# The second block's values begin 64 bytes behind the weights modulo 256, in place of 192

### Which function is being tuned?

```python
h = jnp.concatenate([meta, x], axis=1)              # 16 + 256 tokens
hn = rms_norm(h, norm_mix_g)
proj = hn @ w_in                                    # 2048 -> 6 * 2048
u, gb_in, gc_in, v_in, ga_lin, gbr_lin = jnp.split(proj, splits, axis=-1)
pooled = causal_multiscale_pool(u)
y_a = jnp.einsum("blgc,gcd->blgd", pooled, pool_w).reshape(b, -1, POOL_WIDTH) * pool_scale
y_b = (gb_in * causal_depthwise_conv(gc_in * v_in, conv_w)) @ conv_out_w
g_a, g_b = jnp.split(jax.nn.sigmoid(jnp.concatenate([ga_lin, gbr_lin], -1) + b_gate), 2, -1)
h = h + (g_a * y_a + g_b * y_b) @ w_o
hn = rms_norm(h, norm_ffn_g)
gate, up = jnp.split(hn @ w_gate_up, 2, axis=-1)    # 2048 -> 2 * 5632
h = h + (jax.nn.silu(gate) * up) @ w_down
return rms_norm(h, norm_final_g)[:, N_META:]
```

### What does the change do?

One constant moves:

```diff
-WEIGHTS_AT, ONE_AT, TWO_AT = 64, 64, 0
+WEIGHTS_AT, ONE_AT, TWO_AT = 64, 64, 128
```

### What does the profiler show before the change?

The page is one execution under the profiler, slowest core; times in us unless marked ns, Lnnn a source line. Parts: engine busy times, 40 slices in busy tenths (PEclk is TensorE's granted clock), DMA queues, the critical chain, the costliest instruction groups (busy, mean ns, idle before and its releaser), DMA issues.

```text
span 3310.8 us, 52153 instructions
## 1 busy us (share of the span) xinstructions
PE 3206.1 (97%) x21958; PEld 2801.9 (85%) x21958; DVE 1671.6 (50%) x2688; ACT 1360.2 (41%) x2179; POOL 174.5 (5%) x252
## 2 busy tenths in 40 slices
PE   6999999979999999998899999999999999999998
PEld 2788888864568799887469999999999999999998
DVE  2322233476662354445775765565555655555444
ACT  3422323344442354334454443444444444444343
POOL 3000000011001001000201000000000000000000
PEclk9999999989999899999899999999999999999999
DMA  9633222237752446332426455555555555555554
GB/s 376 233 122 115 92 96 89 82 112 272 271 193 100 167 141 208 129 132 98 173 73 211 159 179 185 189 185 193 194 194 187 172 196 192 195 194 193 195 192 159
DMA packets 152826, 566.09 MB, mean 171 GB/s; under 512 B 17520, under 2 KB 17648, under 8 KB 151440
## 3 DMA queue, kind: packets, MB, share of 16 engines
q1 hardware_dynamic: 146160, 529.52, 46.3%
q0 software_dynamic: 6432, 33.23, 2.9%
HBM read 550.10 MB, written 12.58 MB: 170 GB/s over the span
## 4 chain that ended last, share of the span: by engine, by line
PE 92%; DVE 3%; DMA 2%; issue 1%; ACT 1%; POOL 1%; SPq 0%; POOLq 0%; DVEq 0%; ACTq 0%
PE ps L793 20%; PE ps L795 20%; PE ps L794 20%; PE ps L782 7%; PE ps L784 7%; PE ps L783 7%; PE ps L703 2%; PE ps L915 2%; PE ps L878 1%; PE ps L901 1%; DMA sb_raw<-in_stream 1%; PE ps L869 1%; PE ps L894 1%; PE ps L710 1%; POOL sb_scr L1766 1%
## 5 line engine op out<-in xcount | busy, mean ns | idle before, releaser
L1337 DVE TENSOR_TENSOR sb_wlo<-sb_raw,sb_whi 128x1024 fp32r<-128x1024 f32 (+1 forms) x808 | 984.5, 1219 | 1262.9 <-ACT sb_whi L987 1261.8
L987 ACT ACTIVATE sb_whi<-sb_raw 128x1024 fp32r<-128x1024 f32 x812 | 853.6, 1052 | 1068.6 <-PE ps L795 841.7
L793 PE MATMUL ps<-sb_hn_hi,sb_whi 128*128 128x256 f32 (+4 forms) x2944 | 821.5, 279 | 4.8 <-DVE sb_hn_lo L1409 4.1
L795 PE MATMUL ps<-sb_hn_hi,sb_wlo 128*128 128x256 f32 (+4 forms) x2944 | 820.5, 279 | 0.0
L794 PE MATMUL ps<-sb_hn_lo,sb_whi 128*128 128x256 f32 (+4 forms) x2944 | 820.4, 279 | 0.0
L793 PEld LDWEIGHTS ps<-sb_hn_hi,sb_whi 128*128 128x128 f32 x2944 | 555.1, 189 | 5.6 <-DVE sb_hn_lo L1409 4.4
L794 PEld LDWEIGHTS ps<-sb_hn_lo,sb_whi 128*128 128x128 f32 x2944 | 555.7, 189 | 0.0
L795 PEld LDWEIGHTS ps<-sb_hn_hi,sb_wlo 128*128 128x128 f32 x2944 | 555.4, 189 | 0.0
L784 PE MATMUL ps<-sb_whi,sb_lo 128*128 128x512 f32 (+1 forms) x968 | 374.9, 387 | 0.0
L782 PE MATMUL ps<-sb_whi,sb_hi 128*128 128x512 f32 x896 | 354.5, 396 | 0.0
L783 PE MATMUL ps<-sb_wlo,sb_hi 128*128 128x512 f32 x896 | 349.2, 390 | 0.0
(11 more groups left out here) (273 smaller groups left out, 4048.1 us busy)
## 6 DMA issues: line engine op xcount, KB each, us to landing
sb_raw<-in_stream SPq DMA_DIRECT2D x896, 512.0 KB, 4.2
sb_T<-in_stream SPq DMA_DIRECT2D x47, 512.0 KB, 9.3
sb_lo_f<-in_stream SPq DMA_DIRECT2D x33, 512.0 KB, 6.1
sb_wlo_f<-in_stream SPq DMA_DIRECT2D x16, 512.0 KB, 6.1
sb_raw<-in_stream SPq DMA_DIRECT2D x18, 384.0 KB, 2.9
sb_T<-in_x POOLq DMA_DIRECT2D x1, 4096.0 KB, 18.3
z_scratch<-sb_scr POOLq DMA_DIRECT2D x16, 256.0 KB, 2.6
sb_zb<-z_scratch POOLq DMA_DIRECT2D x16, 256.0 KB, 2.9
```

The source lines that it names most:

```text
L793: PE.matmul(o, whi[:, s, w], xh, start=k == 0, stop=False)
L795: mm = PE.matmul(o, wlo[:, s, w], xh, start=False, stop=k == g.kt - 1)
L987: AC.activation(whi[:, s, 0:width], raw_of(n)[:, 0:width], ACT.Copy).then_inc(*hi.up((g.id, c)))
L1337: VE.tensor_tensor(wlo[:, s, 0:width], raw_of(n)[:, 0:width], whi[:, s, 0:width].bitcast(F32), ALU.subtract).then_inc(*lo.up((g.id, c)))
```

### How fast was the old version?

| | before |
|---|---|
| time, median of 3 runs | 3309.53 us (3305.07 to 3340.12) |
| profiled execution, its time | 3312.15 us |
| its span | 3310.8 us |
| TensorE matmul busy (share of the span) | 3206.1 us (97%) |
| TensorE weight load busy | 2801.9 us (85%) |
| VectorE busy | 1671.6 us (50%) |
| ScalarE busy | 1360.2 us (41%) |
| GpSimd busy | 174.5 us (5%) |
| share of TensorE in the chain that ended last | 92% |
| mean granted TensorE clock | 0.983 of full speed |

### What was predicted before the run?

TensorE's matmul pace was taken to bound the second block. Products of 256 columns staying at 113.2 ns and 258-column and longer ones regaining at most 10 us summed to -10 to 0 us: 3312 us, range 3280 to 3360.

### Did it help?

The edit cost 0.96% of the run time.

The kernel after takes 3352.07 us (median of 10 executions, 3345.78 to 3354.45); in the same session the kernel before takes 3316.64 us. The ratio is 1.0096, with an interval of 1.007 to 1.0122: about 1% slower.

What follows compares the result with a forecast made beforehand.

Steps and rivals of the forecast that it cites:

- likeliest case: Second block's matmuls: 256-column products stay at 113.2 ns, 258-column ones keep most of their cost; sum -10 to 0 us.
- the class with the most weight (0.51): Whole kernel: a time within 1% of the kernel before, chance 0.51.
- the rival that was given for a loss (64 behind collides, 3355 us): Second block: 64 behind collides with weight loads as 128 seems to, 46 us; slower by over 1% had chance 0.35.
- TensorE's pace alone can move the end.: Second block: TensorE is busy for all 200 us of its feed-forward stretch, one matmul per 113.2 ns; no instruction changes.
- The first block's 512 columns at 0 behind and 256 columns at 192 behind fit one line: Both blocks: 219.4 ns and 113.2 ns a matmul fit 0.415 ns a column plus 7.0 ns fixed; both positions equally good.
- 272 columns at 128 behind cost 4.2 ns more than the line, other odd starts as much.: 272-column matmuls: 124.0 ns against 119.8 by the line; starts between 0 and 192 cost 4 to 5 ns.
- 64 behind is as good as 0 and 192, so the sum is -10 to 0 us.: Second block: 9600 products and 768 of the convolution stay at 113.2 ns if unread position 64 is equally good.
- 258 columns might regain 4.5 ns each.: Second block: 258-column and longer products, moved from 184 to 56 behind and similar, regain at most 4.5 ns each, 10 us.
- The strongest way to slower: 10,368 x 4.4 ns = 46 us.: Second block: 64 behind collides with weight loads, giving 3355 us; slower by over 1% had chance 0.35.
- A position has one pace.: Matmuls of both blocks: each start behind the weights was read as having a single pace, as 113.2 ns at 192.

### Why was the prediction right in its range and wrong in its likeliest case?

The kernel took 3352.07 us against 3316.64 before. The main cause of the measured outcome: with the second block's values 64 bytes behind the weights modulo 256, most of its matmuls of 256 columns go one per 117.8 ns in place of 113.3, without any wait. In the profiled executions that is 28.0 us in the feed-forward part (6336 matmuls x 4.45 ns = 28.2) and 10.1 us in the mixing part ahead of it, less 2.7 in the last product of that, which went the other way. With less in all that lies ahead (2.4) and more in the final norm (0.7), that makes the 33.7 us between the spans. Moving the weights and the first block along, so that the distance is 192 again, gave 3312.4 us against 3313.2 for the kernel before. With the normed values alone put back to 192, their gate and up products went one per 113.3 ns again, and the down products, still at 64, one per 117.7.

That the outcome lies within 1%, the class with the most weight (0.51), is luck. The ratio is 1.0096 with an interval to 1.0122, and what happened is the rival that was given for a loss (64 behind collides, 3355 us), not the likeliest case. The range held because its upper end, 3360 us, took that rival in.

- *TensorE's pace alone can move the end.* Right. Matmul busy time grew by 33.9 us and the span by 33.7, with every other engine's within 0.7 us.
- *The first block's 512 columns at 0 behind and 256 columns at 192 behind fit one line, 0.415 ns a column plus 7.0 ns, so 0 and 192 cost the same.* The line was misread. The stretch of 190 us counted 866 matmuls, but 56 of them were transposes of 128 columns, and the rest have the roles exchanged (the weights stream and the values are loaded). In a stretch without either, the first block's 512 columns go one per 226.7 ns, and 226.7/512 and 113.3/256 are both 0.443 ns a column: no fixed term. That the two positions look alike held, for the shorter of the paces at 192.
- *272 columns at 128 behind cost 4.2 ns more than the line, other odd starts as much.* By their starts the pace is 126.7 ns, as some of the 121 matmuls counted in 15 us lapped the window's edges; against 272 x 0.443 = 120.5 that is 6.2 ns more. The sign was right, but not the reading by position alone: at 0 behind, where the change puts them, they still take 125.3 ns.
- *64 behind is as good as 0 and 192, so the sum is -10 to 0 us.* This step failed. It read two good positions as evidence on a third, and so put the cost of 64 at nothing. In the feed-forward part the matmuls at 64 went one per 117.8 ns in place of 113.3, which is 28.0 us. With 34 waits put into that part, the stretches behind them came to the short pace in 23 cases at 192 and in none at 64.
- *258 columns might regain 4.5 ns each.* They went from 120.0 to 119.3 ns in most of their stretches, 0.7 ns each.
- *The strongest way to slower: 10,368 x 4.4 ns = 46 us.* This is what came. The price per matmul was right (4.45 ns), the count too high: some 9,100 matmuls went from the short pace to the long one, and some 770 the other way. That it is the weight loads with which 64 collides was not shown.
- *A position has one pace.* This was taken for granted, and it does not hold. With the normed values alone moved, to 64 or back to 192, the pace changed with the operand from one matmul to the next. But with breaks put in, one tile at one position went at 113.2 ns before a 2.56 us wait and at 117.6 after it. A wait is not needed for it either: in the kernel before two groups of 192 products, both at 192 and with no idle time of over 0.05 us between them, went at 117.8 and at 113.3 ns, products of 258 columns lying between. The pace follows from the distance to the weights together with a condition that such events change. That would also explain how 40 executions of the kernel before fall into two groups about 29 us apart, close to the 28 us that the feed-forward part's 6336 matmuls are worth; this is argued, as none of the longer ones was profiled.

The lines behind the second point, of the kernel before: the transposes between 310 and 500 us, then the first and the last start of six steps of 512 columns in 1.36 us.

```profile
L826 PE MATMUL ps<-sb_const,sb_scr 128*128 128x128 f32 x56 | 8.7, 272 | 0.0
```

```profile
149.62 0.39 PE L793 MATMUL ps<-sb_hi,sb_whi 128*128 128x512 f32 x1
...
150.98 0.39 PE L793 MATMUL ps<-sb_hi,sb_whi 128*128 128x512 f32 x1
```

The Trainium skill, "TensorE: Matmul & The Clock Gate", section "Back-to-back issue gap", puts the gap of an isolated matmul at N/2.4 + 2.5 ns, which is an estimate of 109.2 ns for 256 columns. The stream here, with a weight load ahead of every matmul, is slower in these traces: 113.3 or 117.8 ns at a granted clock of 1.00. The same page, "Step-by-step: what each phase is for", has TensorE read SBUF by two independent ports, one for the streamed operand and one for the weights. The runs here show the pace depending on the distance between the addresses of the two operands. Whether it is these two reads that meet is not shown.

What stays open: what condition a break, a change of columns or a change of the clock leaves behind, and what meets what. The streamed reads could meet the weight loads, or the writes of ScalarE and VectorE into the weight tiles; no run tells these apart. A simple exchange, in which one condition favours 192 and the other 64, would give 11 short stretches at 64 where 192 had 23; there were none, so in some conditions both are long.

### What carries over to other kernels?

A saturated TensorE stretch still has a pace to be read: starts over time, in a stretch free of other matmuls and long enough that the edges don't count. If the same product shows two paces in one trace, the place of the streamed operand relative to the weights (here modulo 256 bytes) is a free thing to try, and it is judged over many executions, as one may catch either pace. A position that is good for one shape is no evidence for an untried position.

### What did the runs show that was not expected?

Two exact paces for the same matmul, 113.3 and 117.8 ns, at full granted clock and with no wait, held over as many as 6336 matmuls. Which one a stretch gets changed at once with the operand's distance to the weights (from hn at 192 to ffn at 64, without a break). It also changed with the position unchanged: after a wait of 2.56 us, after the granted clock had fallen to half and risen again, and after products of 258 columns with no wait. Moving one of the three reads of a triple to the better position (the low part of the normed values) did not make even one of its three matmuls go at the short pace on average: the feed-forward stretch stayed at 1701 matmuls in 200 us. Earlier in that run the same products went at a third pace, 117.0 ns.
